# R transposed in bf16 and evicted by ScalarE, two buffers for the fp32 states, late v transposes moved into the first head, C evicted by ScalarE

### Which function is being tuned?

```python
y_a = (bg * _conv_rows(cg * xa, p['conv_w'], n_rows)) @ p['conv_out_w']
...
kb = k * beta[..., None]
lower = jnp.where(strict, jnp.einsum('bhncd,bhnsd->bhncs', kb, k) * decay, 0.0)
tmat = lower + jnp.eye(CHUNK, dtype=jnp.float32)
rhs = jnp.concatenate([v * beta[..., None], kb * jnp.exp(gc)[..., None]], axis=-1)
sol = lax.linalg.triangular_solve(tmat, rhs, left_side=True, lower=True, unit_diagonal=True)
...
a_intra = jnp.where(incl, jnp.einsum('bhncd,bhnsd->bhncs', q, k) * decay, 0.0)
def step(s, inp):
    u_i, w_i, qd_i, kd_i, a_i, gl_i = inp
    v_new = u_i - jnp.einsum('bhck,bhkv->bhcv', w_i, s)
    o_i = jnp.einsum('bhck,bhkv->bhcv', qd_i, s) + jnp.einsum('bhcs,bhsv->bhcv', a_i, v_new)
    s = s * gl_i[..., None, None] + jnp.einsum('bhck,bhcv->bhkv', kd_i, v_new)
    return s, o_i
```

### What was edited?

Level 0: R is now the transpose of RT, turned by bf16 transposes and copied by ScalarE, where before it was Yh times the identity in fp32, masked by VectorE. RT is made for both directions ahead of X1 and of Am's second half. C is copied out of PSUM by ScalarE. The fp32 states have two buffers. v of heads 5 to 7 is turned inside head 0, and the second turn of the gate rows comes one step earlier.

```diff
-        So32 = carve(512, F32).rearrange("p (d n) -> p d n", d=2)
+        So32 = [carve(512, F32).rearrange("p (d n) -> p d n", d=2), So32b[:]]
...
-        sqb = [scrb[0][:], scrb[1][:], flat(ktok), zs]
+        sqb = [flat(ktok), scrb[0][:], scrb[1][:], zs]
...
-                if i == 22:
-                    row_turn(1)
-            row_turn(0)
-            for h in (5, 6, 7):
-                v_turn(h)
+                if i >= 22:
+                    row_turn(23 - i)
...
-                return (f_dve if by[1][0] in "CXDB" else f_act).at(by)
+                return (f_dve if by[1][0] in "XDB" else f_act).at(by)
...
+            def first_r(h):          # TensorE, in place of merge_m(h, 0)
+                for d in range(2):
+                    q.wait_ge(*ya_dve.at((h, d, "rt")))
+                    q.wait_ge(*dx_act.at((h, d, 1, "a")))
+                    for t in range(8):
+                        i = e.transpose(bank(2 + d).bitcast(BF16)[:, t * 128:(t + 1) * 128], RT[d][:, t, :], identb)
+                    i.then_inc(*m_mm.up((h, d, 0)))
...
             for h in range(H):       # TensorE
                 fill(h, "T")
                 fill(h, "C0")
+                if h == 0:
+                    v_turn(5)
...
                     fill(h, ("X0", "X1")[g])
+                    if h == 0:
+                        v_turn(6 + g)
...
-                merge_m(h, 0)
+                first_r(h)
                 fill(h, "H2")
                 fill(h, "H3")
...
+                if name[0] == "C":   # ScalarE
+                    q.wait_ge(*(cv_dve.at((h - 1, "conv")) if h > 0 else pa_act.at((22, "silu"))))
+                    if h > 1:
+                        q.wait_ge(*ho_dve.at((h - 2, "n")))
+                    e.activation(out=scr[0][:, cols], in_=b, func=AF.Identity).then_inc(*f_act.up(key))
...
+            def first_r(h):          # ScalarE
+                for d in range(2):
+                    q.wait_ge(*m_mm.at((h, d, 0)))
+                    e.activation(out=flat(Rm[d]), in_=bank(2 + d).bitcast(BF16), func=AF.Identity).then_inc(*r_act.up((h, d, 0)))
...
                 for g in range(2):   # ScalarE
+                    fill(h, ("C0", "C1")[g])
                     exponent(h, g, "y")
+                    if h == 0:
+                        v_out(6 + g)
                     exponent(h, g, "a")
...
                 fill(h, "H0")
                 fill(h, "H1")
+                first_r(h)
                 for lv in range(1, 7):
                     if lv == 1:
                         fill(h, "H2")
                         fill(h, "H3")
...
-                if name[0] == "C":   # VectorE
-                    q.wait_ge(*(cv_dve.at((h - 1, "conv")) if h > 0 else pa_act.at((22, "silu"))))
-                    e.tensor_copy(out=scr[0][:, cols], in_=b).then_inc(*f_dve.up(key))
-                    return
...
-                    if lv == 0:
-                        e.tensor_tensor(out=Rm[d], in0=t8(pst[d]), in1=over(merge[d][0], 8), op=ALU.mult).then_inc(*m_dve.up((h, d, 0)))
...
-                        if k > 0:
-                            q.wait_ge(*st_state[d].at(k - 1))
-                        e.scalar_tensor_tensor(out=So32[:, d, :], in0=cur, scalar=gl, in1=ps, op0=ALU.mult, op1=ALU.add).then_inc(*s_out.up((d, k)))
+                        if k > 1:
+                            q.wait_ge(*st_state[d][k % 2].at(k - 2))
+                        e.scalar_tensor_tensor(out=So32[k % 2][:, d, :], in0=cur, scalar=gl, in1=ps, op0=ALU.mult, op1=ALU.add).then_inc(*s_out.up((d, k)))
...
             for h in range(H):       # VectorE
                 for g in range(2):
-                    if g:
-                        fill(h, "C1")
                     y_and_a(h, g, "y")
                     if h > 0:
                         scan_v(h - 1, g)
                     if not g:
-                        fill(h, "C0")
-                    fill(h, ("X0", "X1")[g])
-                    y_and_a(h, g, "a")
-                    y_hat(h, g)
+                        fill(h, "X0")
+                        y_and_a(h, g, "a")
+                        y_hat(h, g)
+                    else:
+                        y_hat(h, g)
+                        first_rt(h)
+                        fill(h, "X1")
+                        y_and_a(h, g, "a")
                     if h > 0:
                         scan_os(h - 1, g)
-                merge_m(h, 0)
-                first_rt(h, 1)
                 k_decayed(h, 0)
```

More of the change, by code:

```diff
@@ L113, in build_nc @@
         stackR = sb("stackR", [128, T], BF16)
+        So32b = sb("So32b", [128, 2, 128], F32)
         glc = sb("glc", [128, 8, 16], F32)
@@ L260, in build_nc @@
         ld_s0 = [sig(f"state_in{i}") for i in range(2)]
-        st_state = [sig(f"state_out{i}") for i in range(2)]
+        st_state = [[sig(f"state_out{d}_{i}") for i in range(2)] for d in range(2)]
         st_y = sig("y_out")
@@ L614, in exponent @@
                             i.then_inc(*dx_mm.up((h, d, g, a)))
+            def first_r(h):
[5 more added lines that the diff above has]
+                    i.then_inc(*m_mm.up((h, d, 0)))
             def merge_m(h, lv):
                 for d in range(2):
-                    if lv == 0:
-                        q.wait_ge(*ya_dve.at((h, d, 1, "yh")))
+                    q.wait_ge(*r_act.at((h, d, lv - 1)))
+                    if lv == 1:
                         q.wait_ge(*ya_dve.at((h, 1, 1, "a")))
[L622 to L626, removed]
                     for t in range(8):
[L628 to L631, removed]
+                        i = e.matmul(bank(2 * d + lv % 2)[:, t * 64:(t + 1) * 64], lhsT=Yh[d][:, t, :], rhs=blocks1(Rm[d], t, MERGE[lv], d), start=True, stop=True)
                     i.then_inc(*m_mm.up((h, d, lv)))
@@ L951, in _ @@
                     row_out(1)
-            row_out(0)
-            for h in (5, 6, 7):
-                v_out(h)
+                    row_out(0)
             def fill(h, name):
@@ L961, in fill @@
                 if name == "T":
+                    if h == 0:
+                        q.wait_ge(*vt_mm.at(4))
                     if h > 0:
@@ L967, in fill @@
                 cols, tt = half_of(name[0] + str(int(name[1]) % 2))
-                if name[0] == "H":
+                if name[0] == "C":
[3 more added lines that the diff above has]
+                    e.activation(out=scr[0][:, cols], in_=b, func=AF.Identity).then_inc(*f_act.up(key))
+                elif name[0] == "H":
                     d = int(name[1]) // 2
@@ L1048, in _ @@
                 fill(h, "T")
+                if h == 0:
+                    v_out(5)
                 for g in range(2):
+                    fill(h, ("C0", "C1")[g])
                     exponent(h, g, "y")
+                    if h == 0:
+                        v_out(6 + g)
                     exponent(h, g, "a")
@@ L1265, in fill @@
                 cols = half_of(name)[0]
-                if name[0] == "C":
-                    q.wait_ge(*(cv_dve.at((h - 1, "conv")) if h > 0 else pa_act.at((22, "silu"))))
-                    e.tensor_copy(out=scr[0][:, cols], in_=b).then_inc(*f_dve.up(key))
-                    return
                 if name[0] == "X":
-                    q.wait_ge(*f_dve.at((h, "C" + name[1])))
+                    q.wait_ge(*f_act.at((h, "C" + name[1])))
                     e.tensor_tensor(out=scr[0][:, cols], in0=scr[0][:, cols], in1=b, op=ALU.mult).then_inc(*f_dve.up(key))
@@ L1315, in y_hat, with first_rt @@
                     e.tensor_tensor(out=Yh[d][:, t, :], in0=Yh[d][:, t, :], in1=over(identb, 4), op=ALU.add).then_inc(*ya_dve.up((h, d, g, "yh")))
-            def first_rt(h, d):
-                q.wait_ge(*ya_dve.at((h, d, 1, "yh")))
-                e.tensor_tensor(out=RT[d], in0=Yh[d], in1=over(merge[1 - d][0], 8), op=ALU.mult).then_inc(*ya_dve.up((h, d, "rt")))
+            def first_rt(h):
+                for d in range(2):
+                    q.wait_ge(*ya_dve.at((h, d, 1, "yh")))
+                    e.tensor_tensor(out=RT[d], in0=Yh[d], in1=over(merge[1 - d][0], 8), op=ALU.mult).then_inc(*ya_dve.up((h, d, "rt")))
             def merge_m(h, lv):
+                b = MERGE[lv]
                 for d in range(2):
-                    if lv == 0 and d == 0:
-                        first_rt(h, 0)
                     q.wait_ge(*m_mm.at((h, d, lv)))
-                    if lv == 0:
-                        e.tensor_tensor(out=Rm[d], in0=t8(pst[d]), in1=over(merge[d][0], 8), op=ALU.mult).then_inc(*m_dve.up((h, d, 0)))
[L1328 to L1333, removed]
+                    if lv == 1:
+                        q.wait_ge(*aside.at((h, d, 1)))
+                    e.tensor_tensor(out=blocks(Mh[d], b, d), in0=bank(2 * d + lv % 2).rearrange("p (t n b) -> p t n b", t=8, b=b),
+                                    in1=blocks(over(merge[d][lv], 8), b, d), op=ALU.mult).then_inc(*m_dve.up((h, d, lv)))
             def u_out(h):
@@ L1358, in scan_os @@
```

(13 more changed lines are left out.)

### What does the profiler show before the change?

One profiled execution on the slowest core, in us unless ns is written; L12 is line 12 of the kernel. 1 busy time (PEld: TensorE's weight loads), 2 busy tenths in 40 slices (PEclk: granted clock), 3 DMA queues, 4 the chain that ended last, 5 costly groups with the idle time before them and its releaser, 6 DMA issues.

```text
span 1197.3 us, 22016 instructions; the slowest of 8 cores (1186.6 to 1197.9 us)
## 1 busy us (share of the span) xinstructions
PE 1058.4 (88%) x8134; PEld 547.2 (46%) x8134; DVE 620.9 (52%) x1071; ACT 494.5 (41%) x711; POOL 101.1 (8%) x210
## 2 busy tenths in 40 slices
PE   1399999999999678989898888989799999999996
PEld 0144444444444354646464554646344444444442
DVE  6411211123788476888788887878447521111123
ACT  3421111123898655656575565657310531111121
POOL 2100000000000111112020211111000000000000
PEclk9999999999999779899899989899999999999998
DMA  8998796442430314050523415040847367730002
GB/s 199 166 171 144 132 155 106 73 106 106 71 71 1 42 38 89 17 101 16 97 40 77 83 34 97 18 82 16 150 117 173 62 110 139 134 67 1 1 36 105
DMA packets 31878, 103.05 MB, mean 86 GB/s; under 512 B 5984, under 2 KB 15712, under 8 KB 24224
## 3 DMA queue, kind: packets, MB, share of 16 engines
q0 software_dynamic: 15840, 79.90, 38.4%
q1 hardware_dynamic: 15936, 21.76, 5.4%
HBM read 168.57 MB, written 12.58 MB: 151 GB/s over the span
## 4 chain that ended last, share of the span: by engine, by line
PE 71%; DVE 9%; ACT 8%; issue 7%; DMA 5%; SPq 0%; DVEq 0%; ACTq 0%; POOL 0%; POOLq 0%
PE ps L404 25%; PE ps L446 13%; PE ps L583 12%; PE ps L389 2%; PE ps L758 2%; PE ps L804 2%; DMA t_ring<-w_ada 2%; PE ps L641 2%; PE ps L649 2%; DMA t_xT<-xT 2%; PE ps L631 1%; PE ps L480 1%; DVE t_scr L1243 1%; DMA sb<-t_arena 1%; ACT t_arena L1004 1%
## 5 line engine op out<-in xcount | busy, mean ns | idle before, releaser
L404 PE MATMUL ps<-t_uT,t_ring 128*128 128x512 bf16 x1408 | 306.4, 380 | 5.2 <-ACT t_uT L862 4.7
L404 PEld LDWEIGHTS ps<-t_uT,t_ring 128*128 128x128 bf16 x1408 | 138.1, 98 | 171.9 <-issue 8.1
L583 PE MATMUL ps<-t_uT,t_ring 128*128 128x512 bf16 x736 | 190.1, 405 | 14.0 <-ACT t_xT L974 4.4
L1164 DVE TENSOR_TENSOR t_arena<-t_scrb,ps 128x1024 bf16<-128x1024 bf16 x38 | 46.4, 1221 | 218.4 <-PE ps L404 218.4
L446 PE MATMUL ps<-t_arena 128*128 128x512 bf16 x704 | 156.3, 379 | 0.0
L875 ACT ACTIVATE t_scrb<-ps 128x1024 bf16<-128x1024 f32 x38 | 38.9, 1024 | 222.5 <-PE ps L404 222.5
L583 PEld LDWEIGHTS ps<-t_uT,t_ring 128*128 128x128 bf16 x736 | 70.1, 102 | 97.6 <-issue 39.2
L822 ACT ACTIVATE t_scrb<-t_xT 128x512 bf16<-128x512 f32 x64 | 39.3, 627 | 180.5 <-DVE t_xT L1118 156.8
L1118 DVE SCALAR_TENSOR_TENSOR t_xT<-ps,t_modx,t_xT 128x512 f32<-128x512 f32 x48 | 36.0, 750 | 137.9 <-PE ps L446 124.7
L446 PEld LDWEIGHTS ps<-t_arena 128*128 128x128 bf16 x704 | 68.7, 98 | 82.5
L480 PE MATMUL ps<-t_uT,t_ring 128*128 128x512 bf16 x384 | 88.7, 384 | 1.2 <-ACT t_uT L835 0.9
(11 more groups left out here) (218 smaller groups left out, 1442.6 us busy)
## 6 DMA issues: line engine op xcount, KB each, us to landing
t_ring<-w_gu POOLq DMA_DIRECT2D x22, 1024.0 KB, 10.0
t_ring<-w_ada POOLq DMA_DIRECT2D x17, 1024.0 KB, 11.8
t_arena<-w_down POOLq DMA_DIRECT2D x16, 704.0 KB, 13.8
t_ring<-w_cxab POOLq DMA_DIRECT2D x8, 1024.0 KB, 16.0
t_ring<-w_qkv POOLq DMA_DIRECT2D x6, 1024.0 KB, 9.9
t_xT<-xT SPq DMA_DIRECT2D x8, 512.0 KB, 16.7
x_s<-t_xT SPq DMA_DIRECT2D x8, 512.0 KB, 2.6
t_ring<-w_zg POOLq DMA_DIRECT2D x8, 512.0 KB, 7.1
```

The lines of the kernel that those rows point to most:

```text
L404: i = e.matmul(ps, lhsT=r[:, o:o + 128], rhs=uT[:, c, half * 512:(half + 1) * 512], start=(c == 0), stop=(c == 7))
L583: m_ = e.matmul(b, lhsT=r[:, part * 1024 + c * 128:part * 1024 + (c + 1) * 128], rhs=uT[:, c, cols], start=(c == 0), stop=(c == 7))
L1164: e.tensor_tensor(out=hT[:, ft, :], in0=scrb[ft % 2][:], in1=gu_pair(2 * ft + 1)[:], op=ALU.mult).then_inc(*hm.up((l, ft)))
```

### How fast was the old version?

| | before |
|---|---|
| time, median of three | 1201.01 us |
| the profiled execution's time | 1200.0 us |
| its span on the slowest core | 1197.9 us |
| TensorE, VectorE, ScalarE busy | 1058.4, 620.9, 494.5 us |
| clock granted to TensorE, mean of the slowest core | 0.950 |
| one head, from one fill T to the next | 54.3 us (568.14 to 622.40) |
| VectorE, adding I to Yh (L1315) | 0.75 us for two |
| VectorE, RT from Yh (L1319), one direction | 0.68 us |
| VectorE, C's copy (L1268), one half | 0.68 us |

### What was expected?

TensorE was taken to set the pace where the change acts, with gaps at level 0 and Z0 at half clock. From 1201 us, 4 us gained in head 0 and 4 us lost over seven heads gave 1201 us, range 1192 to 1210.

### Did it help?

The kernel now needs 0.56% less time.

| | before | after |
|---|---|---|
| time, median | 1202.34 us (five runs with those taken beside the changed kernel) | 1195.76 us |
| ratio | | 0.9944, 95% interval 0.9925 to 0.9964 |
| the profiled execution's time | 1200.0 us | 1196.6 us |
| its span on the slowest core | 1197.9 us | 1195.0 us |
| TensorE, VectorE, ScalarE busy | 1058.4, 620.9, 494.5 us | 1056.3, 592.3, 518.6 us |

What follows compares the result with a forecast made beforehand.

Steps and rivals of the forecast that it cites:

- The second state buffer gives nothing: Stores of the fp32 states: a second buffer was put at no gain, the stores being 7 us and more apart.
- its lower end: Whole kernel: ScalarE and VectorE overlap better and the half clock after the gap shortens, 1193 us; faster by over 0.2%: 0.35.
- R's mask on VectorE was hidden: Level 0: the 2.35 us mask ended at 589.93, TensorE reached level 1 only at 591.68, so removing it is worth nothing.
- what level 0 loses: Level 0: X1 1.7 us later, R turned only 0.2 us earlier, Z0 at about 589.1 instead of 588.32.
- the price of it: Level 0 of the heads: 0.6 us lost in each of seven heads, +4 us.
- the sum: Whole kernel: 1201 - 4 + 4 = 1201 us, no change; within 0.2%: 0.36.
- The way to slower that was named: Level 0: idle 3.3 us a head instead of 2.3 keeps half clock longer, 1208 us; slower by over 0.2%: 0.29.
- head 0: Start of head 0: turned v leave the path, gate rows land at about 410 against 414.18, 4 us gained.

### Where the prediction was right and where it was wrong

It forecast no change, 1201 us, in a range of 1192 to 1210 us. The change made the kernel 0.56% faster, 1195.76 us for 1202.34. The range held the time, but the forecast of no change missed, and one step did it.

**The step that failed: "The second state buffer gives nothing, as the stores are 7 us and more apart."** The stores are that far apart (8.3 us at least), but the step named no landing time to set against the distance. Most stores landed in about 1.6 us. Two, in the scan behind head 7, were issued at 851.07 and 851.49 us, some 6 us after a load of 1 MB (w_dn_out), and took 11.9 and 14.07 us. Until they had landed VectorE stood still, for 5.15 us for one state and 2.27 us for the other, and the scan and TensorE with it. The second buffer alone, put into the kernel before, took 8.3 us off (ratio 0.9931) with the stores just as slow. This is the main cause of the measured outcome. Without the buffer, the other two parts (turning v of heads 5 to 7 inside head 0 at -3.4 us, the new way to R and C at +4.2 us) would by their sum have left the time within 1 us of before, the forecast no change. All that was needed was in the trace of before, in the chain of waits ("DMA sb<-t_arena", 14.07 us) and in the landing times, whose longest is 14.1 us beside a median of 1.6.

That the range held the time all the same was luck as far as this term goes: its lower end was reasoned from better overlap and a shorter time at half clock behind the gap, and the 8.3 us came from elsewhere and just fitted in.

The Trainium skill (DMA: Bandwidth & Descriptors, section on queues, rings and completion order) says that each DMA engine takes its queues in turn, a whole packet at a time. The trace of the kernel before agrees with stores that take turns with large loads: those that landed after 11.9, 14.07 and 5.1 us did so while the queue of the large loads took 96.5%, 85.9% and 64.9% of the DMA engines' time, and two in the heads, where that queue took under 1%, landed after 2.9 and 2.7 us. No run here varied the load, so that the load is the cause is argued from this comparison and not shown by an experiment.

**Right, as far as shown: R's mask on VectorE was hidden.** It was forecast to be worth nothing. VectorE lost 28.6 us of work, and its wait for TensorE at level 1 rose from 12.4 to 34.1 us. No run took the mask away by itself.

**Right in the one head read: what level 0 loses.** It was forecast that TensorE would wait for X1 before H1 because the two-bank rotation needs X1 read, that R would be turned 0.2 us earlier, and that Z0 would start 0.8 us later since ScalarE's two copies of R stand ahead of H2. Counted from the head's T, R was turned 0.5 us earlier (17.32 for 17.86 us) and Z0 started 0.75 us later (20.93 for 20.18 us). The waits are those named, 1.6 us on X1 and 2.0 us on H2.

**Too small, and made good by luck: the price of it.** The loss was put at 0.6 us in each of seven heads, +4 us. Heads 1 to 6 lost 5.1 us against the kernel before, 0.85 us each. Against the kernel with everything but the new way to R, RT, X1 and C they lost 6.3 us, 1.05 us each. Over the whole kernel that part cost 4.2 us (ratio 0.9944 for 0.9909), close to the forecast 4 only because the same part made head 0 3.0 us shorter, which the sum did not hold. The way to slower that was named, a longer idle time at level 0 that keeps the clock at half for longer, came true in part: in the head read the idle time was 3.6 us instead of 2.3, and the half-speed stretches of heads 1 to 6 rose from 37.5 to 41.0 us.

**Right in kind: head 0.** It was forecast that the landing of the gate rows, some 2 us after the last issue, would set the first exponent and that 4 us would be won. The wait on that landing is there (1.75 us), though the exponent begins 3.0 us after the end of the last issue. From the turn of the rows to the first exponent it is 3.4 us less on the cores read and 4.0 us less as a mean of cores. Turning v of heads 5 to 7 inside head 0, with nothing else but ScalarE's earlier copy of the rows, gave 3.4 us (ratio 0.9972). It lengthens head 0 from 51.2 to 52.9 us, which the sum had left out.

**The sum again.** The buffer at -8.3 and the late turns of v at -3.4 us make -11.7 us; the kernel with both took 10.9 us less. With the part on R and C at +4.2 us the changed kernel comes to -6.7 us, as measured, but only because that +4.2 is itself the difference between the two.

**What the loss in the heads comes from.** The part on R, RT and C is not slow in itself. With X1 moved back ahead of the adds and RT, and nothing else changed, the kernel took 1181.03 us: 13 us less than the changed kernel and 9 us less than the one without that part (0.9834 / 0.9909 = 0.9924). So the order of one eviction, whose bank TensorE needs next, turned a gain of about 9 us into a loss of about 4. About 1.2 us of it in the head looked at is the shorter way to level 1, and more goes with the clock: half-speed stretches in heads 1 to 6 fell from 41.0 to 30.7 us. Whether copying H2 ahead of R would also take away the wait before Z0 wasn't tried.

### What carries over to other kernels?

Before a second buffer is called worthless, read the longest time to landing beside the median, over the whole program: one slow store can hold up a serial chain once and cost more than all other parts of a change. Where evictions free banks in rotation, an engine's program should first read out the bank that TensorE needs next, ahead of work that TensorE needs only after it. And price a change by its parts: here a gain of 11 us hid a loss of about 4 that one moved line turns into a gain of about 9.

### What did the runs show that was not expected?

A 64 KB store that mostly lands in 1.6 us took up to 14.1 us on the slowest core of the kernel before (13.1 us on that of the changed kernel and of the one with the buffer alone).

A shorter gap ahead of Z0 and an earlier begin gave back more than their own length. With VectorE reading X1 out first, the way from T to level 1 was 1.2 us shorter, but heads 1 to 6 were 1.6 us shorter each, with the clock at half speed for 30.7 us of them together in place of 41.0. Why the clock came back earlier can't be told from these runs, only that it did so where TensorE's wait for X1 had gone and the one for H2 had become 0.4 us shorter.
